# Stationary columns in halves or quarters, in three products of a hybrid decoder step

### Which function is being tuned?

```python
# values product, for each group of 4 heads of 64 channels
p = jnp.exp(s - m)
o = jnp.einsum("brchqk,brckhd->brcqhd", p, vv) / jnp.swapaxes(den, -1, -2)[..., None]
...
# product within a chunk of 128 tokens, 16 heads of 64 channels, float32
cb = jnp.einsum("bclgn,bcsgn->bclsg", Cm, Bm)
y_diag = jnp.einsum("bclsg,bclsge,bcsgep->bclgep", cb, decay_ls, xdt)
...
# router logits: 4 coarse columns and 32 fine ones, from 1024 channels
lc = xf @ w_rc.astype(jnp.float32) + b_rc.astype(jnp.float32)
lf = (xf @ w_rf.astype(jnp.float32) + b_rf.astype(jnp.float32)).reshape(n, N_EXPERT_GROUPS, EXPERTS_PER_GROUP)
```

### What does the change do?

Each product with 128 stationary columns becomes two with 64 columns (the values product, the product within a chunk) or four with 32 columns (the logits). Each part writes the same columns of the PSUM tile in its own 64 or 32 partitions. The moving operand is the same in all parts, and all semaphore waits and increments stay where they were.

```diff
@@ -895,9 +895,10 @@
                     slots = (u,) if not wide else ((0, 1))
                     for h in range(HG):
                         for w, slot in enumerate(slots):
-                            last = nc.tensor.matmul(p_o[:, h * HD:(h + 1) * HD], PT[:, g, h, w, :],
-                                                    v[:, slot, g, h * HD:(h + 1) * HD],
-                                                    start=(w == 0), stop=(w == len(slots) - 1))
+                            for r in (slice(0, 64), slice(64, 128)):
+                                last = nc.tensor.matmul(p_o[r, h * HD:(h + 1) * HD], PT[:, g, h, w, r],
+                                                        v[:, slot, g, h * HD:(h + 1) * HD],
+                                                        start=(w == 0), stop=(w == len(slots) - 1))
                     last.then_inc(s_o, 1)
@@ -1826,8 +1827,9 @@
                     for h in range(g * GH, (g + 1) * GH):
                         if h % 4 == 0:
                             pe.wait_ge(s_M, n * NQ + (h // 4 + 1))
-                        last = nc.tensor.matmul(p_yd[:, (h % GH) * HD:(h % GH + 1) * HD], M[:, h // 4, h % 4, :],
-                                                xdt[:, h * HD:(h + 1) * HD], start=True, stop=True)
+                        for r in (slice(0, 64), slice(64, 128)):
+                            last = nc.tensor.matmul(p_yd[r, (h % GH) * HD:(h % GH + 1) * HD], M[:, h // 4, h % 4, r],
+                                                    xdt[:, h * HD:(h + 1) * HD], start=True, stop=True)
                     last.then_inc(s_yd, 1)
@@ -2570,7 +2572,9 @@
                     for k in range(KT):
-                        last = nc.tensor.matmul(p_l[:, 0:NR], hnT[:, k, :], wr[:, k, :], start=(k == 0), stop=(k == KT - 1))
+                        for c in range(0, 128, 32):
+                            last = nc.tensor.matmul(p_l[c:c + 32, 0:NR], hnT[:, k, c:c + 32], wr[:, k, :],
+                                                    start=(k == 0), stop=(k == KT - 1))
                     last.then_inc(s_l, 1)
```

### What does the profiler show before the change?

The page is one execution under the profiler, slowest core; times in us unless marked ns, Lnnn a source line. Parts: engine busy times, 40 slices in busy tenths (PEclk is TensorE's granted clock), DMA queues, the critical chain, the costliest instruction groups (busy, mean ns, idle before and its releaser), DMA issues. The chain is left out here.

```text
span 2126.4 us, 29089 instructions
## 1 busy us (share of the span) xinstructions
PE 1875.1 (88%) x11611; PEld 1655.0 (78%) x11611; DVE 1214.7 (57%) x1278; ACT 815.9 (38%) x1173; POOL 403.1 (19%) x387
## 2 busy tenths in 40 slices
PE   7999999989996999898976998975999999999960
PEld 6899999978886887676745998764788888888850
DVE  4333333326655320576735545327988888888846
ACT  5211111114332331232224222123777777777732
POOL 0000000036441221222230000003722111111003
PEclk9999999999997999999977999986999999999985
DMA  7355555354435966644335434327999999999947
GB/s 233 131 167 171 166 166 172 129 163 118 139 103 149 222 176 159 224 162 143 125 129 179 119 99 135 138 99 281 384 401 411 404 410 402 405 403 406 403 193 267
DMA packets 202471, 472.37 MB, mean 222 GB/s; under 512 B 34581, under 2 KB 160309, under 8 KB 189280
## 3 DMA queue, kind: packets, MB, share of 16 engines
q1 hardware_dynamic: 140416, 321.84, 43.0%
q0 software_dynamic: 16720, 73.60, 10.3%
q10 hardware_dynamic: 45200, 75.06, 9.5%
HBM read 375.53 MB, written 121.93 MB: 234 GB/s over the span
## 5 line engine op out<-in xcount | busy, mean ns | idle before, releaser
L2882 DVE TENSOR_TENSOR k_w_lo<-expert_raw,k_w_hi 128x4096 fp32r<-128x4096 f32 x96 | 424.2, 4421 | 70.9 <-ACT k_w_hi L2826 70.9
L2826 ACT CAST k_w_hi<-expert_raw 128x4096 fp32r<-128x4096 f32 x96 | 348.5, 3632 | 107.4 <-PE k_pu L74 67.6
L72 PE MATMUL a_acc<-a_w_hi,x_hi 128*128 128x256 f32 x648 | 186.7, 288 | 0.3 <-DVE x_lo L231 0.3
L73 PE MATMUL a_acc<-a_w_lo,x_hi 128*128 128x256 f32 x648 | 184.9, 285 | 0.0
L74 PE MATMUL a_acc<-a_w_hi,x_lo 128*128 128x256 f32 x648 | 184.9, 285 | 0.0
L72 PEld LDWEIGHTS a_acc<-a_w_hi,x_hi 128*128 128x128 f32 x648 | 125.9, 194 | 0.7 <-DVE x_lo L231 0.5
L74 PEld LDWEIGHTS a_acc<-a_w_hi,x_lo 128*128 128x128 f32 x648 | 125.9, 194 | 0.0
L73 PEld LDWEIGHTS a_acc<-a_w_lo,x_hi 128*128 128x128 f32 x648 | 125.8, 194 | 0.0
L72 PE MATMUL k_pu<-k_w_hi,k_x_hi 128*128 128x512 f32 x256 | 105.2, 411 | 8.3 <-DVE k_w_lo L2882 8.3
L72 PE MATMUL k_po<-k_w_hi,k_h_hi 128*128 128x512 f32 x256 | 102.6, 401 | 10.6 <-DVE k_h_lo L2903 10.6
L72 PE MATMUL k_pg<-k_w_hi,k_x_hi 128*128 128x512 f32 x256 | 102.2, 399 | 2.6 <-DVE k_x_lo L2887 2.6
(11 more groups left out here) (485 smaller groups left out, 4822.1 us busy)
## 6 DMA issues: line engine op xcount, KB each, us to landing
expert_raw<-in_w_expert_gate SPq DMA_DIRECT2D x32, 2048.0 KB, 10.4
expert_raw<-in_w_expert_up SPq DMA_DIRECT2D x32, 2048.0 KB, 11.9
expert_raw<-in_w_expert_down SPq DMA_DIRECT2D x32, 2048.0 KB, 11.4
m_T<-in_cache_kv_w SPq DMA_DIRECT2D x72, 256.0 KB, 4.2
scratch_o_moe<-k_out ACTq DMA_DIRECT2D x32, 512.0 KB, 11.3
a_w<-in_w_in SPq DMA_DIRECT2D x15, 1024.0 KB, 7.2
scratch_u_tm<-m_T ACTq DMA_DIRECT2D x81, 128.0 KB, 2.2
scratch_o_moe<-e_zeros POOLq DMA_DIRECT2D x8, 1024.0 KB, 5.1
```

The costliest lines, as they stand in the source:

```text
L72: nc.tensor.matmul(out, one_pass(a_hi), one_pass(b_hi), start=(i == 0), stop=False)
L73: nc.tensor.matmul(out, one_pass(a_hi), one_pass(b_lo), start=False, stop=False)
L2826: nc.scalar.copy(one_pass(w_hi[:, kind, :]), raw[:, c % NRAW, :]).then_inc(s_hi, 1)
L2882: nc.vector.tensor_tensor(one_pass(w_lo[:, kind, :]), raw[:, c % NRAW, :], w_hi[:, kind, :], ALU.subtract).then_inc(s_lo, 1)
```

### How long did it take before?

| | before |
|---|---|
| median of 3 executions | 2131.03 us (2129.38 to 2134.65) |
| span of the profiled execution | 2126.4 us |
| TensorE products busy | 1875.1 us, 88% of the span |
| TensorE weight loads busy | 1655.0 us, 78% |
| VectorE busy | 1214.7 us, 57% |
| ScalarE busy | 815.9 us, 38% |
| DMA | 222 GB/s on average |

### What was expected?

TensorE, fullest in prompt attention and scan, was taken as bound by stationary loads: of net 27 us about 70%, 19 us, plus 1 us for the router, 2131 - 20 = 2111 us, rounded up to 2113 us, from 2100 to 2135 us.

### Faster or slower?

New time over old: 0.9894, so faster.

The kernel with the change took 2107.56 us (median; 2105.67 to 2108.98) against 2130.61 us, a ratio of 0.9894 with a 95% interval from 0.9876 to 0.9912: faster by 23 us.

A forecast was written before the change was run, and what follows sets the result against it.

The forecast's parts named there:

- The main cause: Prompt attention and prompt's scan: products bound by loads, different column strips run at the same time; net 27 us back.
- Halves behave like the quarters seen elsewhere: Values product and product within a chunk: two halves overlap as four quarters do, giving back 19 us and 16 us.
- The 30%: Attention and scan: TensorE idles on VectorE's chain, so only about 70% of net 27 us was kept, 19 us.
- The price of changing the width: Attention and scan: entering and leaving the narrow form costs 0.2 us for each of 40 groups, 8 us back.
- The logits: Router logits in 9 tiles: 1.5 against 2.2 us a tile, less switches, 1 to 4 us; 1 us kept.
- The 24 ns: Logits: least cost of a quarter record, taken from existing products of 32 columns; 64 such replace 16 of 135 ns.
- one 70% for both phases: Prompt attention and prompt's scan: about 70% of the net 27 us kept for both together, 19 us.
- The strongest way to be slower: Halves load one after the other, nothing gained, switches of 49 groups add 8 to 10 us: 2140 us; slower 0.14.

### Why was the prediction right in its total, and wrong in two of its terms?

The forecast was 2113 us, with 2111 us as its plain sum; 2107.56 us was measured. That the total came out was partly luck: the logits gave 8 us more than forecast and the scan 5 us less, and these two misses nearly cancelled.

**The main cause, as forecast.** The change saves load time on TensorE, because the parts of a stationary matrix that write different partitions load and multiply at the same time. In prompt attention TensorE's products are busy for about 90% of the time, and a group of eight records took 0.80 us from its start to the next product; with halves its 16 records took 0.61 us, and the groups twice as large went from 1.84 to 1.08 us. That parts in different strips overlap, and not that they are short, is what makes the time: 64 quarter records of the logits took 0.70 us when the strips (the parts' 32 output partitions) took turns, 1.89 us when each strip had all its products before the next, and 2.19 us when all wrote the same 32 partitions. The Trainium skill, "TensorEngine Tiling (Array Packing)", section Key Properties, states that different tiles can execute loads and products in parallel; by that rule strips in turn must be faster than one strip, and these runs agree, with 0.70 against 2.19 us.

**Halves behave like the quarters seen elsewhere: right.** The forecast took the unseen form with 64 columns from rows with 32 columns. The busy time of attention's loads fell from 38.6 to 20.8 us, by 17.8 us where 19 us were forecast. With this part alone the kernel took 8.5 us less (ratio 0.9960), where its loads less the switches, times 0.7, come to some 10 us. The 30% was kept back for idle time, but the trace has another reason for it: the busy time of the loads says more than the steps between products. By these steps the 24 groups gave back 12 times 0.19 and 12 times 0.76 us, less 0.09 us each for the way in: about 9 us, and nearly all of that arrived.

**The price of changing the width: about right.** Ahead of a values product the step between starts grew from 0.15 to 0.24 us, ahead of the logits from 0.23 to 0.32 us. The Trainium skill, "TensorEngine Tiling (Array Packing)", section Key Properties, has TensorE drained when the tiling mode changes. These 0.09 us agree with that, though no run here tells a drain from another cost of the switch. In attention's twelve small groups it eats about half of the 0.19 us saved; the large ones keep over 0.6 us. The forecast's 0.2 us a group was on the careful side, as the start-to-start times above hold the way out already.

**The logits: the term was mis-sized by nine times.** The forecast allowed a quarter record no less than 24 ns, found 1 to 4 us in nine tiles, and kept 1 us of it, as some would be lost in waits for ScalarE. Measured were 11 ns a record, and 9.4 us less with the logits alone in quarters (ratio 0.9956). The 24 ns were the busy time of the loads in a product with 32 stationary but 128 moving columns, whose step is 36 ns a record from start to start. There the moving columns set the pace: the quarter product of sample attention with 256 of them steps by 0.57 us for eight records, 71 ns each.

```profile
785.34 0.64 PE L1413 MATMUL d_prow<-m_T,d_PT 128*32 128x256 f32 x8
785.91 0.39 PE L980 MATMUL d_z_acc<-d_z_w_hi,x_hi 128*128 128x256 f32 x1
```

That is 0.28 ns for a moving column in both, and for the logits' 36 columns it gives 10 ns a record, close to the 11 ns measured: the rows of the kernel before held the right price. The waits took little of it: in seven of nine tiles the logits follow the output projection without a wait, and each of these gave back 1.01 us less 0.09 us for the way in. A second piece was overlooked: the last two tiles' logits stand bare at the end of the phase, behind waits, and the very last at half the clock (granted clock 0.50, before and after). That one group fell from 3.63 us

```profile
1424.06 3.63 PE L2573 MATMUL i_pl<-i_wr,i_hnT 128*128 128x36 f32 x16 [0.67 <-ACT i_hnT L2536]
```

in the kernel before to 1.19 us

```profile
1407.95 1.19 PE L2576 MATMUL i_pl<-i_wr,i_hnT 128*32 128x36 f32 x64 [0.68 <-ACT i_hnT L2538]
```

in the kernel after.

**The scan: one 70% for both phases was too much here.** Its loads less the switches, times 0.7, come to 9 us; with this part alone the kernel took 4.0 us less (ratio 0.9981, interval 0.9970 to 0.9992). Each of the eight chunks has two groups of products. With the second group alone in halves the kernel took 4.9 us less (ratio 0.9977); with the first alone the ratio was 0.9995, from 0.9983 to 1.0008, no gain that can be told from nothing. Behind the second group come the sums that VectorE's next step waits for, and in the third chunk VectorE reached the second outputs 0.5 us sooner. Behind the first group come products of the gate projection. In the third chunk nobody on the path waits for them, and VectorE reached the first outputs 11.3 us after the chunk's start in every variant. In the sixth VectorE does wait for them, 5.22 us before and 4.71 us with the first group in halves, and there the first group's saving comes through; so it does in the second chunk, and in the fifth with both groups in halves. So much of the first group's saving was not on the path, but not all, and an average share for idle time hid the difference between the groups.

**The clock probably took some of the scan's gain.** In the fourth chunk it did. Before, TensorE waited 2.52 us for VectorE and went on at the full rate:

```profile
955.76 1.13 PE L1815 MATMUL e_p_yo<-e_hT,e_bct 128*128 128x512 f32 x2 [2.52 <-DVEq L1692]
956.72 1.02 PE L1822 MATMUL e_p_st<-e_xw,e_xb 128*128 128x512 f32 x2
957.58 1.90 PE L1829 MATMUL e_p_yd<-e_xdt,e_M 128*128 128x64 f32 x16
959.31 0.35 PE L1789 MATMUL e_p_misc<-e_da,e_upto 128*128 128x16 f32 x2
```

After, with all three parts changed, the wait was 2.99 us and the products behind it slowed down:

```profile
944.63 1.13 PE L1816 MATMUL e_p_yo<-e_hT,e_bct 128*128 128x512 f32 x2 [2.99 <-DVEq L1693]
945.59 1.75 PE L1823 MATMUL e_p_st<-e_xw,e_xb 128*128 128x512 f32 x2
947.27 1.98 PE L1831 MATMUL e_p_yd<-e_xdt,e_M 128*64 128x64 f32 x32
949.18 0.28 PE L1790 MATMUL e_p_misc<-e_da,e_upto 128*128 128x16 f32 x1
```

The windows of four microseconds behind the waits have the granted clock, 1.00 of 2.4 GHz before

```profile
956.00:960.00 4.00, 4.00 (x26) 3.04 (x26) 1.86 (x3) 0.00 (x0) 0.00 (x0) 1.00 0.19 71
```

and 0.59 after, most of it at the lower level of 1.2 GHz:

```profile
945.00:949.00 4.00, 4.00 (x36) 2.11 (x34) 1.73 (x3) 0.00 (x0) 0.00 (x0) 0.59 0.14 52
```

In this chunk the halves took 1.91 us to the next start, more than the 1.73 us of full columns before. That the longer wait made the clock fall is argued, not shown: with only the second group in halves the same wait was 2.47 us and the clock fell all the same. Over the whole phase the granted clock was 0.93 in three kernels with the old scan, 0.91 in the two with both groups in halves, 0.92 with the second group alone and 0.90 with the first alone, one trace of each. The times of all executions point the same way. Among those with a mean granted clock of 0.932, five with only the scan's product in halves have a median of 2125.2 us and six of the kernel before 2131.5 us; at 0.935 it is 2120.7 us (three) against 2128.2 us (nine). At an equal clock the scan's part is thus worth 6 to 7.5 us, but it ran at a median clock of 0.932, the kernel before at 0.934. Whether the change itself lowered the clock stays open.

**The sum.** 9.4 + 8.5 + 4.0 = 21.9 us from the three parts alone, 23 us measured together: within the intervals they add up, as the barriers between phases let one expect.

**The strongest way to be slower** (halves load one after the other, 2140 us) didn't come about: 16 half records in 0.61 us are 38 ns each with the way out, against 100 ns for a full one.

### What carries over to other kernels?

A float32 product with few moving columns is bound by its stationary loads; cut its stationary columns into strips that write different partitions, and let neighbouring instructions take different strips, because the same strips in another order gain nothing. Take the price of a narrow record from the step between starts, not from busy time, and scale it to your own moving columns or take a row with as few. Ask for each group, not for each phase, whose next step waits for it, in every chunk and on every engine. Groups that stand bare at a phase's end, behind waits and at the lower clock, are worth more than their load time at the full clock says.

### What I had not expected of the hardware

- 64 loads of 32 columns and their 64 products, in four strips in turn, took 0.70 us: 11 ns a pair, a tenth of the 107 ns of a pair with 128 columns.
- Order alone moves this from 0.70 to 1.89 us. At 1.89 us for 64 records it is 30 ns for 32 columns, close to a quarter of the 107 ns for 128: a strip by itself pays by the column.
- A group whose products are twice as fast can, behind a wait, take as long as the slow form at the full clock: 1.91 us for halves at the lower level, 1.73 us for full columns at the higher.
